# Five norm sums folded to one tile on GpSimd, a finer first load, and a read-out cut in two

## The edit

There are four parts. At five norms (all but the first and the final one) GpSimd goes on folding until one tile of squares is left, two more additions each, and TensorE multiplies one tile by the ones instead of three. The first loads are cut finer: the gain of the first norm comes alone (GMIX, 8 columns), the first two weight blocks in halves, the first piece of the context in four parts, the other constants are requested later by ScalarE, and 13 unread products are left of the 31. VectorE scales two pieces of the second context part (`spread(1, 0)` and `spread(1, 1)`) earlier in its program. The four blocks of `out_b` and the eight `read` steps alternate in two halves: two blocks, four reads, two blocks, four reads.

```diff
--- before.py
+++ after.py
@@ -50,7 +50,7 @@
 YW = CC - Y0
 BLK = 1024
 RING, WIDE = 6, 8
-UNREAD = 31
+UNREAD = 13
 QBANK = (3, 4, 5, 6, 3, 4, 3, 4)
 NEG = -1e30
 
@@ -107,9 +107,8 @@
     assert n == 16
     for r in range(READS):
         s += (kv(1) if r in KV_SCAN else []) + [("within", r)]
-    s += kv(len(left) - 2) + [("out_b",)]
-    for r in range(READS):
-        s += [("read", r)]
+    s += kv(len(left) - 2) + [("out_b", 4), ("out_b", 5)] + [("read", r) for r in range(4)]
+    s += [("out_b", 6), ("out_b", 7)] + [("read", r) for r in range(4, READS)]
     s += kv(1) + [("to_features",)] + kv(1) + [("gate",)]
     return s
 
@@ -125,7 +124,7 @@
 
     s = [("in", y) for y in INPUTS[:HELD]]
     for x in SCHEDULE:
-        s += {"kv": lambda: [KV_UNITS[x[1]]], "v_pair": lambda: [KV_UNITS[x[1]], KV_UNITS[x[1] + 1]], "project": lambda: [("in", y) for y in INPUTS[HELD:]], "out_b": lambda: [("out", k) for k in range(4, 8)],
+        s += {"kv": lambda: [KV_UNITS[x[1]]], "v_pair": lambda: [KV_UNITS[x[1]], KV_UNITS[x[1] + 1]], "project": lambda: [("in", y) for y in INPUTS[HELD:]], "out_b": lambda: [("out", x[1])],
               "gate": lambda: [("glu", 0), ("glu", 1)] + [("out", k) for k in range(4)]}.get(x[0], list)()
     for l in (0, 1):
         if l:
@@ -193,6 +192,7 @@
         COL = place("COL", [P, NCOL])
         IDENT, ONES = place("IDENT", [P, P]), place("ONES", [P, P])
         EPSC = place("EPSC", [P, 1])
+        GMIX = place("GMIX", [P, KT])
         RHO8 = place("RHO8", [P, 16])
         SMALL = place("SMALL", [P, 4, 16])
         ring_off = cursor[0]
@@ -320,11 +320,12 @@
 
 
         w_ld = [sem(f"w_loaded{s}") for s in range(WIDE)]
-        w_used, wu_ld, w_gain = sem("w_used"), [sem(f"u_weights_loaded{t}") for t in range(HELD)], sem("w_times_gain")
+        w_used, wu_ld, w_gain = sem("w_used"), [sem(f"u_weights_loaded{t}") for t in range(HELD + 2)], sem("w_times_gain")
         w_gain_pool = sem("ring_w_times_gain")
         mask_ld = sem("mask_loaded")
         const_ld, mem_ld, bc_ld, attn_ld = sem("const_loaded"), sem("mem_loaded"), sem("b_c_loaded"), sem("attn_loaded")
         x_ld, own_ld = [sem(f"x_loaded{c}{h}") for c in range(3) for h in range(2)], sem("own_x_loaded")
+        x0_ld, gain_ld = [sem(f"first_x_loaded{p}") for p in range(4)], sem("gain_loaded")
         ready, par_vec, par_kr, par_pe, par_act = (sem(x) for x in ("ready", "par_vec", "par_impulse", "par_transposed", "par_bt_copied"))
         par_kt = sem("par_impulse_tokens")
         kv_copy, kv_out, kv0_out = sem("kv_copied"), [sem(f"kv_out{x}") for x in range(3)], sem("kv0_out")
@@ -390,12 +391,13 @@
             dv.memset(EPSC[:], 1e-6).then_inc(ready, 1)
             dv.memset(ONES[:], 1.0).then_inc(ready, 1)
             do = chain(par_vec)
+            dv.wait_ge(gain_ld, 16)
+
+            for t, ld, k, n in ((0, 0, 0, 4), (0, 1, 4, 4), (1, 2, 0, 4), (1, 3, 4, 4), (2, 4, 0, 8), (3, 5, 0, 8)):
+                dv.wait_ge(wu_ld[ld], 16)
+                w = WU[t][:, k * P:(k + n) * P].rearrange("p (k c) -> p k c", k=n)
+                dv.tensor_tensor(w, w, GMIX[:, k:k + n].unsqueeze(2).to_broadcast([P, n, P]), ALU.mult).then_inc(w_gain, 1)
             dv.wait_ge(const_ld, 32)
-
-            for t in range(HELD):
-                dv.wait_ge(wu_ld[t], 16)
-                w = WU[t][:].rearrange("p (k c) -> p k c", k=KT)
-                dv.tensor_tensor(w, w, col("g_mix0", 0, KT).unsqueeze(2).to_broadcast([P, KT, P]), ALU.mult).then_inc(w_gain, 1)
             R = [AS[:, k, :] for k in range(17)]
 
             def cmul(out_r, out_i, ar, ai, br, bi, t1, t2, t3, t4):
@@ -503,6 +505,8 @@
 
             spread(0, 2)
             spread(0, 3)
+            spread(1, 0)
+            spread(1, 1)
 
             def pw(x, j):
                 return x[:, :, j:j + 8].unsqueeze(3).to_broadcast([P, 16, 8, 16])
@@ -538,8 +542,6 @@
                 do(dv.tensor_copy(CRD[rr, :, c], CR[rr]))
                 do(dv.tensor_scalar(NCID[rr, :, c], CI[rr], -1.0, None, ALU.mult))
             t = [T3[:].rearrange("p t i c -> p (t i c)")[:, 256 * k:256 * k + 256].rearrange("p (t w) -> p t w", t=16) for k in range(4)]
-            spread(1, 0)
-            spread(1, 1)
             cmul(BBR[:], BBI[:], b16(fr), b16(fi), BR[:], BI[:], *t)
             spread(1, 2)
             spread(1, 3)
@@ -970,12 +972,14 @@
                 s0 = PCH[c].start
                 for t in range(4):
                     n = 4 * c + t
-                    if c == 0:
-                        pe.wait_ge(w_gain, t + 1)
                     if n >= 6:
                         pe.wait_ge(*pv.at(f"u{(n - 6) % 4}{'ab'[(n - 6) // 4]}"))
                     for k in range(KT):
-                        if t == 0 and k % 4 == 0:
+                        if c == 0 and k % 4 == 0:
+                            pe.wait_ge(w_gain, 2 * t + k // 4 + 1 if t < 2 else t + 3)
+                        if c == 0 and t == 0 and k % 2 == 0:
+                            pe.wait_ge(x0_ld[k // 2], 16)
+                        elif t == 0 and k % 4 == 0:
                             pe.wait_ge(x_ld[2 * c + k // 4], 16)
                         mm = pe.matmul(PS[:, n % 6, 0:cols], WU[t][:, k * P:(k + 1) * P], XC[:, k, s0:s0 + cols], start=k == 0, stop=k == KT - 1)
                     mm.then_inc(u_done, 1)
@@ -1110,11 +1114,11 @@
                     mm = pe.transpose(PS[:, 4 + j // 4, (j % 4) * P:(j % 4 + 1) * P], YG[:, j].rearrange("p g h -> p (g h)"), IDENT[:])
                 mm.then_inc(y_feat, 1)
 
-            def out_b():
-
-                pe.wait_ge(yc_made, 2)
-                for k in range(4, 8):
-                    rows(("out", k), YC[:, k - 4, :], k == 4, 0)
+            def out_b(k):
+
+                if k == 4:
+                    pe.wait_ge(yc_made, 2)
+                rows(("out", k), YC[:, k - 4, :], k == 4, 0)
 
             def gate():
 
@@ -1148,9 +1152,8 @@
                             pe.wait_ge(*na[q].at(f"sq{k // 3}"))
                         mm = pe.matmul(PS[:, 7, h:RW], ONES[:], SQ[:, k, h:], start=k == 0, stop=k == KT - 1)
                 else:
-                    pe.wait_ge(folded[q], 2)
-                    for k in range(3):
-                        mm = pe.matmul(PS[:, 7, h:RW], ONES[:], SQ[:, k, h:], start=k == 0, stop=k == 2)
+                    pe.wait_ge(folded[q], 4)
+                    mm = pe.matmul(PS[:, 7, h:RW], ONES[:], SQ[:, 0, h:], start=True, stop=True)
                 mm.then_inc(nt[q], 1)
 
             def xg(h):
@@ -1321,12 +1324,23 @@
                 sp.dma_start(XC[:, 4 * h:4 * h + 4, PCH[c]], a["ctx"][:, 4 * h:4 * h + 4, PCH[c]]).then_inc(x_ld[2 * c + h], 16)
 
             def u_weights_at(t):
-                sp.dma_start(WU[t][:], a["w"][t]).then_inc(wu_ld[t], 16)
-
-            u_weights_at(0)
-            context_at(0, 0)
-            context_at(0, 1)
-            u_weights_at(1)
+                sp.dma_start(WU[t][:], a["w"][t]).then_inc(wu_ld[t + 2], 16)
+
+            def first_u_weights_at(t, h):
+                x = slice(BLK // 2 * h, BLK // 2 * h + BLK // 2)
+                sp.dma_start(WU[t][:, x], a["w"][t][:, x]).then_inc(wu_ld[2 * t + h], 16)
+
+            def first_context_at(p):
+                sp.dma_start(XC[:, 2 * p:2 * p + 2, PCH[0]], a["ctx"][:, 2 * p:2 * p + 2, PCH[0]]).then_inc(x0_ld[p], 16)
+
+            first_u_weights_at(0, 0)
+            first_context_at(0)
+            first_context_at(1)
+            first_u_weights_at(0, 1)
+            first_context_at(2)
+            first_context_at(3)
+            first_u_weights_at(1, 0)
+            first_u_weights_at(1, 1)
             u_weights_at(2)
             u_weights_at(3)
             sp.dma_start(MR[:], a["memT"]).then_inc(mem_ld, 16)
@@ -1359,7 +1373,7 @@
                         pool.wait_ge(xsum, n)
                         pool.tensor_tensor(ACC[:, c % 2, 0:cols], ACC[:, c % 2, 0:cols], SQX[:, k % 4, 0:cols], ALU.add).then_inc(xsum, 1)
 
-            pool.wait_ge(x_ld[1], 16)
+            pool.wait_ge(x0_ld[3], 16)
             for t, nm in ((CR, "c_re"), (CI, "c_im"), (BR, "b_re"), (BI, "b_im"), (DD, "d_diag")):
                 pool.dma_start(t[:], a[nm]).then_inc(bc_ld, 16)
             summed(0)
@@ -1430,6 +1444,9 @@
                 pool.wait_ge(*na[q].at("sq2"))
                 pool.wait_ge(folded[q], 1)
                 pool.tensor_tensor(SQ[:, 0:2, h:], SQ[:, 0:2, h:], SQ[:, 6:8, h:], ALU.add).then_inc(folded[q], 1)
+                for k in (1, 2):
+                    pool.wait_ge(folded[q], k + 1)
+                    pool.tensor_tensor(SQ[:, 0, h:], SQ[:, 0, h:], SQ[:, k, h:], ALU.add).then_inc(folded[q], 1)
 
             pool.wait_ge(within_done, 1)
             for i in range(2):
@@ -1454,10 +1471,8 @@
 
         @block.scalar
         def _(act):
+            act.dma_start(GMIX[:], a["cols"][:, 0:KT]).then_inc(gain_ld, 16)
             act.preload_act_table_set("natural_log_exp_and_others")
-
```

(9 more changed lines are left out.)

## The computation

```python
def rms_norm(x, g):
    y = x * lax.rsqrt(jnp.mean(x * x, axis=-1, keepdims=True) + EPS)
    return y * g

def trunk(x, ...):
    for layer in range(2):
        h = rms_norm(x, norm_mix[layer])
        if layer == 0:
            proj = h @ w_in_even                  # u | q | k | v
            y_a = s5_mixer(u, ...)                # x (associative scan), GLU
            y_b = swa_attention(rope(q), rope(k), v, ...)
            x = x + concatenate([y_a, y_b]) @ w_out_even
        else:
            b, c, z = split(h @ w_in_odd, 3)
            x = x + (b * causal_conv(c * z)) @ w_out_odd
        h = rms_norm(x, norm_xattn[layer])
        x = x + cross_attention(h, mem_k[layer], mem_v[layer], ...)
        h = rms_norm(x, norm_ffn[layer])
        x = x + conv_ffn(h, ...)
    return rms_norm(x, norm_final)
```

## Where the time went without the edit

| what | before |
|---|---|
| median of 3 runs | 659.68 us (659.37 to 660.03) |
| the profiled execution's own time | 661.13 us |
| its span, slowest core (core 0) | 659.3 us, granted TensorE clock 0.994 |
| its fastest core (core 7) | 653.0 us, clock 1.000 |
| TensorE busy on core 0 | 647.2 us (98%) |
| VectorE, ScalarE, GpSimd busy on core 0 | 338.6, 117.8, 107.2 us |
| clock in the stretch from 229 to 257 us | 0.88 on core 0, 0.94 on four others, 1.00 on cores 1, 4 and 7 |
| HBM traffic over the span | 242 GB/s; 285 GB/s in the first 40 us |

### Its profile

How to read it: one execution, slowest core, us unless ns; L and a number is a source line. 1 busy time by engine, 2 the same in 40 slices (tenths; PEclk the granted TensorE clock), 3 DMA queues, 4 the chain that set the end, 5 groups by cost and what they waited for, 6 DMA issues and landing times.

```text
span 659.3 us, 12232 instructions; the slowest of 8 cores (653.0 to 659.3 us)
## 1 busy us (share of the span) xinstructions
PE 647.2 (98%) x5008; PEld 591.4 (90%) x5008; DVE 338.6 (51%) x980; ACT 117.8 (18%) x353; POOL 107.2 (16%) x124
## 2 busy tenths in 40 slices
PE   8999999999999989999999999999999999999997
PEld 7576679787878889989999999999999899999996
DVE  1899995664899501533533333453354154443334
ACT  1151002323400104121110111110011231111112
POOL 1587505007770000101000000010010010000000
PEclk9999999999999989999999999999999999999999
DMA  8980669998448776977999988888897389888881
GB/s 239 316 271 2 152 207 234 162 267 262 122 128 200 247 211 212 309 285 248 277 312 295 317 284 279 293 265 288 286 283 241 128 260 298 294 289 287 292 283 39
DMA packets 48551, 159.28 MB, mean 242 GB/s; under 512 B 6512, under 2 KB 12160, under 8 KB 47488
## 3 DMA queue, kind: packets, MB, share of 16 engines
q1 hardware_dynamic: 39312, 136.26, 64.2%
q0 software_dynamic: 3456, 15.29, 9.9%
q10 hardware_dynamic: 5728, 6.95, 3.7%
HBM read 150.05 MB, written 9.35 MB: 242 GB/s over the span
## 4 chain that ended last, share of the span: by engine, by line
PE 85%; DVE 9%; DMA 2%; issue 1%; ACT 1%; SPq 0%; ACTq 0%; DVEq 0%
PE PS L861 42%; PE PS L884 18%; PE PS L938 7%; PE PS L899 3%; PE PS L872 2%; DMA WU<-in_w 2%; PE PS L923 2%; PE PS L980 1%; PE PS L1178 1%; PE PS L1216 1%; PE PS L1073 1%; PE PS L876 1%; PE PS L1028 1%; DVE AS L417 1%; PE PS L1040 1%
## 5 line engine op out<-in xcount | busy, mean ns | idle before, releaser
L861 PE MATMUL PS<-XG,W 128*128 128x134 f32 (+3 forms) x1888 | 226.6, 278 | 0.0
L861 PEld LDWEIGHTS PS<-XG,W 128*128 128x128 f32 x1888 | 221.8, 189 | 0.1
L884 PE MATMUL PS<-HID,W 128*128 128x136 f32 (+2 forms) x768 | 95.3, 277 | 0.0
L884 PEld LDWEIGHTS PS<-HID,W 128*128 128x128 f32 x768 | 91.2, 189 | 0.0
L786 DVE TENSOR_TENSOR G<-PS,RSTD 128x106 f32<-128x106 f32 (+1 forms) x44 | 11.7, 266 | 125.6 <-PE PS L861 119.4
L980 PE MATMUL PS<-XC,WU 128*128 128x384 f32 (+1 forms) x192 | 58.3, 461 | 2.3 <-DVE UJ L461 1.6
L861 PE MATMUL PS<-MR,W 128*128 128x256 f32 x256 | 58.1, 382 | 0.0
L980 PEld LDWEIGHTS PS<-XC,WU 128*128 128x128 f32 x192 | 35.9, 189 | 23.8 <-DVE UJ L461 2.6
L861 PEld LDWEIGHTS PS<-MR,W 128*128 128x128 f32 x256 | 47.8, 190 | 8.9 <-issue 1.8
L938 PE MATMUL PS<-W,MR 128*128 128x256 f32 x224 | 49.6, 381 | 0.0
L938 PEld LDWEIGHTS PS<-W,MR 128*128 128x128 f32 x224 | 42.2, 190 | 7.6 <-issue 1.9
(11 more groups left out here) (303 smaller groups left out, 768.7 us busy)
## 6 DMA issues: line engine op xcount, KB each, us to landing
W<-in_w SPq DMA_DIRECT2D x244, 512.0 KB, 5.5
KVB<-in_smemkv POOLq DMA_DIRECT2D x4, 1024.0 KB, 10.4
XC<-in_ctx SPq DMA_DIRECT2D x4, 768.0 KB, 17.2
scratch_uj<-UJ ACTq DMA_DIRECT2D x4, 532.0 KB, 8.8
UG<-scratch_uj POOLq DMA_DIRECT2D x8, 266.0 KB, 15.7
WU<-in_w SPq DMA_DIRECT2D x4, 512.0 KB, 13.6
out_memkv<-KVS ACTq DMA_DIRECT2D x8, 256.0 KB, 9.3
TMR<-scratch_tm POOLq DMA_DIRECT2D x1, 2048.0 KB, 12.5
```

The source lines that it names most:

```text
L861: mm = pe.matmul(out, w[:, k * P:(k + 1) * P], rhs(k), start=k == 0, stop=k == KT - 1)
L884: mm = pe.matmul(acc(o, h), w[:, o * P:(o + 1) * P], x, start=first and o % 3 == 0, stop=closes is not None, skip_group_check=True)
```

## Forecast, written ahead of the run

The prediction took TensorE, busy for 98% of the span, to bound the kernel. Its terms summed as 659.7 - 5.6 - 1.5 - 1.3 + 1.0 = 652.3 us, range 649.5 to 657.0.

## Measured

The edit cost 0.71% of the run time.

The kernel became slower: it took 662.1 to 665.4 us where the kernel before took 659.9 us in the median, a ratio of 1.0071 with a 95% interval of 1.0051 to 1.0091, so about 664.6 us. The prediction was 652.3 us.

A forecast was written before the change was run, and what follows sets the result against it.

The forecast's parts named there:

- +1.0 us for all five norms: At the five norms: sum 0.5 us shorter, TensorE waits about 0.9 us for folds, 0.4 us slower at one; together +1.0 us.
- the finer loads: At the start: finer loads let the first real product start before 11.26 us; 1.5 us gained.
- the wait that the earlier scaling removes: At the start: TensorE's wait of 1.28 us on VectorE's scaling goes; 1.3 us gained.
- the thinner warm-up: At the start, part of the way to 662 us: fewer unread products leave the first products at a low clock.
- The stall behind the reads: Behind the read steps: two halves shorten the 2.68 us stall and keep the clock up; 5.6 us gained on the slowest core.
- The strongest way to the other side: Whole kernel: stall stays, first products at low clock, folds cost 1 us at every norm; 662 us; chance of slower 0.07.

## Afterwards

### Why the prediction was wrong

**The main cause: the folds.** The kernel was forecast at 652.3 us, 1.1% faster, and became 0.7% slower (ratio 1.0071, interval 1.0051 to 1.0091), mainly because the sum of squares moved to an engine that finished too late. At the norms of the two cross-attentions the first added fold took 2.36 us in place of 0.47: it ran beside VectorE's blend of the memory keys, an operation on two tiles of SBUF (the on-chip memory) that lasts 2.85 us, and ended 0.29 us after it. TensorE waited 1.5 and 1.9 us there and about 0.4 us at the three other norms. With the folds added to the alternation of output blocks and reads, a core at full clock (granted clock above 0.985) took 657.7 us in place of 653.5; with the blend moved to another time, and the folds kept, 653.4. So the folds cost about 4 us, and it was the meeting with the blend that cost it: 3.6 us at the norms on each core looked at in the profile, and on some cores TensorE's clock behind the longest wait as well (0.76 for 7 us on one).

The Trainium skill, "SBUF — State Buffer", section "Who interferes with whom", says that a VectorE instruction with two inputs in SBUF contends with a GpSimd instruction that reads SBUF for a shared port pair, that the pair is an exclusive lock, and that the order of issue decides who is blocked. The rows agree: the blend began 0.08 us behind a fold and took 2.85 us where it takes 2.34 to 2.35 us alone, and the next fold, which began during the blend, ended only 0.29 us after it.

**The step that failed at the norms.** The prediction took +1.0 us for all five norms. It read one norm, layer 1's mixer, estimated a fold at 0.62 us, the records saved at 0.5 us and the loss there at 0.4 us, and said that the others had similar or more slack. The sizes were a little high: a fold took 0.42 to 0.48 us, and the sum became 0.36 us shorter. At the three norms without a blend the products behind the sum came 0.16 to 0.23 us later, so there the step was on the safe side. At the two with a blend they came 1.3 and 1.75 us later. What failed was to carry one norm over to the others without reading what VectorE did at each: the norm with the most slack ahead of its sum was one of the two that lost most. A row of the kernel before already told of it: the blend of the keys took 2.85 us beside the last fold of then, and the like blend of the values, with no fold beside it, 2.34 us.

**The step that failed at the start.** This was the largest miss: the prediction took -1.5 us for the finer loads and -1.3 us for the wait that the earlier scaling removes, and together they cost 2.7 us. The second term held: with the earlier scaling and the alternation a core took 652.4 us, 3.8 us under the kernel before on the same chip, where the alternation alone gave 2.3. The first had the wrong sign: with the finer loads as well a core took 656.2 us on another chip, where the kernel before took 655.8. The prediction named the limit itself, that VectorE's chain begins behind the last gains, and then let the earlier start of TensorE through as a gain. On core 5 that chain began at 20.74 us where it had begun at 20.55, and delivered 1.7 us later than before (69.2 against 67.5 us), while TensorE came 3.1 us earlier. The difference became 4.98 us of idle time where 0.23 had been, and the 32 records behind it ran at 10.69 us in place of 8.08. The sum on this core, -3.1 for the earlier arrival, +4.75 for the longer wait, +2.6 for the slower records and -1.24 for the wait that went, is +3.0 us by these terms, and +2.8 us by the start of the next product.

Of VectorE's 1.7 us, 0.1 had gathered by 65 us, and the rest came from a second meeting of the same kind: a product of 256 columns took 2.00 us in place of 0.42 beside GpSimd's scaling of a weight block, which began at 65.14 us where it had begun at 68.64. Each of the four full-clock cores that waited 3.1 us or more has this meeting, and the two others do not. On two of the four the chain was late besides, as the last gains ended 2.1 and 2.2 us later. No run took this meeting away by itself, so its share is read off the rows and not tried.

**The clock was a cost of the wait.** The 2.6 us are the clock, not the products: behind the idle time the granted clock was 0.50 for 5 us, where it was 1.00 in the same work before; when the wait was filled with 16 products that nobody reads, the same 32 records took 8.08 us, with only 13 unread products at the start. The prediction had the thinner warm-up as the danger for the clock. On two of the six full-clock cores the clock did fall there, to 0.59 and 0.67 from 11 to 15 us, behind waits of 2.0 and 2.75 us for the context; they are the two that then waited least for VectorE and had the shortest spans. A third core waited 2.7 us for the context and kept 1.00. The larger cost was the longer wait 60 us later. The Trainium skill, "TensorE: Matmul & The Clock Gate", section "HAM oscillation — how this bites in real kernels", describes a wait for data that throttles the array, so that the products behind it start slow again. The rows here agree: behind waits of 3.1 to 5.0 us the 32 records took 9.7 to 11.0 us, and behind waits of up to 1.1 us 8.08.

**What held.** The stall behind the reads went with the cut: the stretch from the output blocks to the GLU's products took 24.2 us on the worst core before and 18.7 to 18.8 us on every full-clock core after, 5.5 us against the 5.6 of the forecast. **The step that failed here** was to take that one core's gain for the kernel's. The best core had only 0.9 us of the stall, and the alternation alone took the largest span from 659.4 to 655.8 us, 3.6 us, and the median one from 655.8 to 653.5 us.

**The strongest way to the other side** was named with 662 us: folds of 1 us at every norm, a low clock at the start, and a stall that stays. That the time came near it is luck, as it came by other terms: the stall went, two norms paid for nearly all of the folds, and the clock cost most in the middle of the first stage. Set against the alternation alone, folds (+4.2 us) and the start with its loads (+2.7 us) lead from a median span of 653.5 to 660.4 us, where 659.5 us were measured for the whole change in its own runs; of the largest spans, 655.8, +4.4 and +2.7 give 662.9 us, where 663.3 were measured.

What stays open is why the stall behind the reads came at all. With 128 tiny records in a row it was there on all eight cores, and with two runs of 64 and larger products between them on few; what TensorE waited for is not shown. Nor was it tried how the loss at the start splits between the finer pieces, their order and the later constants.

### What to carry to other kernels

Work that moves to another engine costs nothing only as long as it ends before the old path did, at each place where it is done; read for each place what the third engine does in that window, and look for operations of the same kind whose durations already differ. A load that lands earlier can bring about such a meeting too. Where an earlier engine feeds a stage together with a slower chain, starting it earlier buys a longer wait, and if TensorE is the one that waits, its clock is paid on top. A gain read off the slowest core is the kernel's only down to the next core.

### What the runs showed of the hardware that was not expected

- A GpSimd addition of 134 to 138 columns took 0.42 to 0.48 us alone and one of 138 columns 2.36 us when it began beside a VectorE operation of 2048 columns on two SBUF tiles; the VectorE operation took 2.34 to 2.35 us alone and 2.85 us when a fold had begun just before it.
- The other way round, a VectorE product of 256 columns took 2.00 us in place of 0.42 when it began beside a GpSimd product of 1024 columns that lasted 1.91 us.
- Behind 3.1 to 5.0 us without work, 32 records of TensorE took 9.7 to 11.0 us in place of 8.0, on one core the first 5 us of them at a clock of 0.50; with 3.84 us of unread products in the gap, 8.08 us.
- A run of 128 records of 64x32 weights was followed by 0.9 to 2.8 us of idle time for which the profile names no wait, on each of eight cores; two runs of 64 with 32 larger records between them by none on most cores, and by 0.2 to 1.1 us on single ones.
